# Spreading a hybrid decoder's 32 output-gate units over its three recurrences

### Which function is being tuned?

```python
z = jnp.einsum('bld,de->ble', h, w_in)
qa, ka, va, ga, gk_lr, qb, fb, ib, gb, ua, ub = _split_cols(z)
...
oa, s_gla_new = _gated_linear_recurrence(...)
oa = _rmsnorm(oa, gla_norm_w) * jax.nn.silu(ga.reshape(B, L, GLA_HEADS, GLA_DV).astype(f32))
...
ob, s_hgrn_new = _gated_linear_recurrence(...)
ob = _rmsnorm(ob, hgrn_norm_w) * jax.nn.sigmoid(gb.reshape(B, L, HGRN_HEADS, HGRN_DV).astype(f32))
ya = jnp.einsum('ble,ed->bld', oa.reshape(B, L, GLA_V).astype(h.dtype), w_proj_a)
yb = jnp.einsum('ble,ed->bld', ob.reshape(B, L, HGRN_V).astype(h.dtype), w_proj_b)
merged = jax.nn.sigmoid(ua) * ya + jax.nn.sigmoid(ub) * yb
```

### What was edited?

The 32 gate units are placed anew. Eight of the HGRN2 gate units ("early", for the second group of HGRN2 heads) go into the first recurrence, beside the modulation's projections, which now fill eight steps whole instead of sixteen by halves. The 16 GLA units follow, twelve in the second recurrence and four in the third, and the last eight HGRN2 units ("late") end in the third. Each of the two later recurrences has four steps without a filler. An early unit's tanh is written straight to its place in `ob` and worked on there, and its matmuls use bank 7 alone, which the modulation uses too, so that both wait for the copy or tanh of what was there before. The order of the weight quads follows the new order of use.

```diff
@@ -67,12 +67,13 @@
 AX = mybir.AxisListType.X
 
 
-Q_ADA = [0, 1, 2, 3, 8, 9, 10, 11, 12, 13, 14, 15]
+Q_ADA = [0, 1, 2, 3, 8, 9, 10, 12, 13, 14, 15, 16]
 Q_QA, Q_KA, Q_VA = 4, 5, 6
-Q_H = [(18, 17, 16), (23, 22, 21)]
-Q_G = [19, 20, 24, 25]
+Q_H = [(19, 18, 17), (24, 23, 22)]
+Q_G = [20, 21, 25, 11]
 Q_P, Q_O, NLOAD = 26, 42, 44
 NQ = 36
+AT = list(range(11)) + [25] + list(range(11, 25))
 
 
 def columns(widths):
@@ -430,15 +431,19 @@
 
 
 
-        UNITS = [(Q_G[m // 4], m, hf, False) for m in range(8) for hf in range(2)]
-        for c in range(16):
-            m, hf = c // 4, c % 2
-            UNITS.append((Q_G[2], m, hf, False) if c % 4 >= 2 else (Q_G[3], 4 + m, hf, True))
+        UNITS = [(Q_G[3], 4 + m, hf, "early") for m in range(4) for hf in range(2)]
+        UNITS += [(Q_G[m // 4], m, hf, "gla") for m in range(8) for hf in range(2)]
+        UNITS += [(Q_G[2], m, hf, "late") for m in range(4) for hf in range(2)]
+        NEARLY, NGLA = 8, 16
 
         def gate_unit(n):
-            q, m, hf, before = UNITS[n]
+            q, m, hf, kind = UNITS[n]
             lo, hi = halves[hf]
-            return q, m, lo, min(hi, SEQ), (7, 5)[n % 2]
+            return q, m, lo, min(hi, SEQ), 7 if kind == "early" else (7, 5)[n % 2]
+
+        def gla_units(n):
+
+            return min(max(n - NEARLY, 0), NGLA)
 
 
         def mod_rows(n):
@@ -459,7 +464,15 @@
         ORDER = [x for k in range(4 * len(MERGE)) for x in [("P", k)] + decode.get(k, [])]
 
 
-        FILL = [[("mod", 8 + c) for c in range(16)], [("gate", c) for c in range(16)], [("gate", 16 + c) for c in range(16)]]
+        def spread(pattern, gate, mod=4):
+
+            out = []
+            for kind in pattern:
+                out.append((kind, {"m": mod, "g": gate, "-": None}[kind]))
+                gate, mod = gate + (kind == "g"), mod + (kind == "m")
+            return out
+
+        FILL = [spread("mmgmggmggmgggmmm", 0), spread("ggg-ggg-ggg-ggg-", NEARLY), spread("gggg--gggggggg--", NEARLY + 12)]
 
         LN0, LN1 = 0, 24
 
@@ -563,23 +576,26 @@
         def gate_tanh(act, n):
             q, m, lo, hi, bank = gate_unit(n)
             act.wait_ge(s_g1, n + 1)
-            since(act, s_g5, min(n - 1, 16))
-            since(act, s_g3, n - 1)
-            act.activation(gb[:, n % 2, :], ps[:, bank, 0:HALF], ACT.Tanh, scale=0.5).then_inc(s_g2, 1)
+            if n >= NEARLY:
+                since(act, s_g5, gla_units(n - 1))
+                since(act, s_g3, n - 1)
+            dst = gb[:, n % 2, :] if n >= NEARLY else ob[:, m, lo:lo + HALF]
+            act.activation(dst, ps[:, bank, 0:HALF], ACT.Tanh, scale=0.5).then_inc(s_g2, 1)
 
         def gate_value(dve, n):
             q, m, lo, hi, bank = gate_unit(n)
-            g, half, before = gb[:, n % 2, :], UNITS[n][2], UNITS[n][3]
+            g, half, kind = gb[:, n % 2, :], UNITS[n][2], UNITS[n][3]
             dve.wait_ge(s_g2, n + 1)
-            if n < 16:
+            if kind == "gla":
                 dve.scalar_tensor_tensor(out=g, in0=g, scalar=1.0, in1=ps[:, bank, 0:HALF],
                                          op0=ALU.add, op1=ALU.mult).then_inc(s_g3, 1)
                 return
             o = ob[:, m, lo:hi]
             if half:
-                dve.tensor_scalar(gdec[:, 8 + m, :], g[:, hi - lo:HALF], 1.0, None, ALU.add)
-            if before:
-                dve.tensor_scalar(o, g[:, 0:hi - lo], 1.0, None, ALU.add).then_inc(s_g3, 1)
+                tail = ob[:, m, hi:hi + DEC] if kind == "early" else g[:, hi - lo:HALF]
+                dve.tensor_scalar(gdec[:, 8 + m, :], tail, 1.0, None, ALU.add)
+            if kind == "early":
+                dve.tensor_scalar(o, o, 1.0, None, ALU.add).then_inc(s_g3, 1)
             else:
                 dve.scalar_tensor_tensor(out=o, in0=g[:, 0:hi - lo], scalar=1.0, in1=o, op0=ALU.add, op1=ALU.mult).then_inc(s_g3, 1)
 
@@ -594,7 +610,7 @@
         def filled(gi, c):
 
             what, n = FILL[gi][c]
-            return n if what == "gate" else None
+            return n if what == "g" else None
 
         def src(buf, pair):
             return buf[:, pair // 2 % 4, pair % 2 * 256:(pair % 2 + 1) * 256]
@@ -661,13 +677,13 @@
             copy_kd(base)
             for c in range(17):
                 even = c % 2 == 0 and 2 <= c <= 12
-                if gi == 0 and c % 2 == 0 and c:
-                    copy_rows(3 + c // 2)
+                if c and FILL[gi][c - 1][0] == "m":
+                    copy_rows(FILL[gi][c - 1][1])
                 if c:
                     square(base + c - 1)
                 if c >= 2 and gi < 2:
                     take_o(base + c - 2)
-                if c and gi:
+                if c and filled(gi, c - 1) is not None:
                     gate_tanh(act, filled(gi, c - 1))
                 if c:
                     scale(base + c - 1)
@@ -712,7 +728,7 @@
             sp.dma_start(gk2[:, :], wgk2).then_inc(s_small, 16)
 
             def load(q, slot):
-                return sp.dma_start(W[:, slot * 4096:(slot + 1) * 4096], wq[q if q < Q_P + KC else q - KC])
+                return sp.dma_start(W[:, slot * 4096:(slot + 1) * 4096], wq[AT[q] if q < Q_P else q if q < Q_P + KC else q - KC])
 
             for q in range(4):
                 load(q, q).then_inc(s_w[q], 16)
@@ -839,21 +855,25 @@
             def gate_proj(n):
                 q, m, lo, hi, bank = gate_unit(n)
                 quad_ready(q)
-                if n == 0:
-                    pe.wait_ge(s_md, 4)
-                since(pe, s_g3, n - 1)
+                if n < NEARLY:
+                    pe.wait_ge(s_mr, 4 + [k for k, u in FILL[0][:FILL[0].index(("g", n))]].count("m"))
+                    since(pe, s_g2, n)
+                else:
+                    if n == NEARLY:
+                        pe.wait_ge(s_md, 4)
+                    pe.wait_ge(s_g3, n - 1)
                 for c in range(KC):
                     mm = pe.matmul(ps[:, bank, 0:HALF], ring[:, q % 4, m % 4, c, :], H[:, c, lo:lo + HALF],
                                    start=(c == 0), stop=(c == KC - 1))
                 mm.then_inc(s_g1, 1)
 
             def fill(what, n):
-                if what == "mod":
-                    half = n % 2
-                    if n > 8 and not half:
-                        mod_turn(n // 2 - 1)
-                    mod_proj(n // 2, range(4 * half, 4 * half + 4))
-                else:
+                if what == "m":
+                    if n > 4:
+                        mod_turn(n - 1)
+                    since(pe, s_g2, [k for k, u in FILL[0][:FILL[0].index(("m", n))]].count("g"))
+                    mod_proj(n, range(KC))
+                elif what == "g":
                     gate_proj(n)
 
 
@@ -1318,12 +1338,13 @@
                 lo, hi = ((0, 1024), (1024, 1536), (1536, 2048))[gi]
                 pool.wait_ge(s_zev, taken(gi, "v"))
                 pool.dma_start(vs_d[:, lo:hi], Vs[:, lo:hi]).then_inc(s_vs[gi], 16)
-                if gi == 1:
+                if gi:
                     pool.wait_ge(s_oc, 16)
                 for c in range(1, 17):
                     root(base + c - 1)
-                    if gi == 1:
-                        gate_apply(pool, filled(gi, c - 1))
+                    n = filled(gi, c - 1)
+                    if n is not None and UNITS[n][3] == "gla":
+                        gate_apply(pool, n)
             pool.wait_ge(s_rec, 3)
             for k in range(3):
                 pool.wait_ge(s_vs[k], 16)
@@ -1536,7 +1557,7 @@
                     dve.wait_ge(s_ot, n + 1)
                     dst = g["out"][:, h * nj + g["first"]:(h + 1) * nj + g["first"], cc * CH:(cc + 1) * CH]
                     o = ps[:, 6, 0:v].rearrange("p (j t) -> p j t", t=CH)
-                    dve.wait_ge(s_g3, 16 + 4 * h + 1 + cc // 2)
+                    dve.wait_ge(s_g3, NEARLY)
                     dve.scalar_tensor_tensor(out=dst[:, 0, :], in0=o[:, 0, :], scalar=halfw[:, 2:3], in1=dst[:, 0, :],
                                              op0=ALU.mult, op1=ALU.mult).then_inc(s_oc, 1)
 
@@ -1550,7 +1571,7 @@
                     if c < 16:
                         mask(base + c)
                         new_state(base + c)
-                    if gi and 1 <= c <= 16:
+                    if 1 <= c <= 16 and filled(gi, c - 1) is not None:
                         gate_value(dve, filled(gi, c - 1))
                     if c % 2 and c <= 11:
                         diffs(8 * gi + (c + 3) // 2)
```

### What did one profiled run look like?

How to read it: one execution, slowest core, us unless ns; L and a number is a source line. 1 busy time by engine, 2 the same in 40 slices (tenths; PEclk the granted TensorE clock), 3 DMA queues, 4 the chain that set the end, 5 groups by cost and what they waited for, 6 DMA issues and landing times.

```text
span 1896.9 us, 25682 instructions
## 1 busy us (share of the span) xinstructions
PE 1684.9 (89%) x8682; PEld 1099.9 (58%) x8682; DVE 612.5 (32%) x1490; ACT 437.5 (23%) x977; POOL 281.5 (15%) x487
## 2 busy tenths in 40 slices
PE   5999789999999999699987869999999999999604
PEld 2854458477857788588877634544444544444303
DVE  1212750586058734100136611111111111111196
ACT  1203651364135433100011211111111111111102
POOL 0000110022001100000000432222222222222200
PEclk8999999999999999899996979999999999999857
DMA  9112541211120197543010548999999999999461
GB/s 398 65 45 103 182 172 45 89 47 50 45 89 3 40 415 282 237 185 134 11 45 1 201 164 334 412 409 402 400 406 412 403 393 399 390 375 382 160 282 45
DMA packets 54955, 410.27 MB, mean 216 GB/s; under 512 B 12819, under 2 KB 16532, under 8 KB 27738
## 3 DMA queue, kind: packets, MB, share of 16 engines
q1 hardware_dynamic: 33970, 365.64, 48.8%
q0 software_dynamic: 19184, 42.58, 5.8%
q10 hardware_dynamic: 1728, 1.05, 0.2%
HBM read 391.78 MB, written 42.07 MB: 229 GB/s over the span
## 4 chain that ended last, share of the span: by engine, by line
PE 67%; DMA 14%; DVE 11%; ACT 5%; issue 2%; POOL 1%; SPq 0%; POOLq 0%; DVEq 0%; ACTq 0%
PE ps L931 11%; PE ps L1078 10%; PE ps L890 9%; DMA arena<-wexp 8%; PE ps L875 7%; PE ps L1083 5%; PE ps L1102 5%; PE ps L961 3%; PE ps L1109 3%; DMA arena<-wq 2%; DVE arena L1495 2%; PE ps L846 2%; ACT arena L605 2%; DMA arena<-yrows 2%; ACT arena L607 2%
## 5 line engine op out<-in xcount | busy, mean ns | idle before, releaser
L1078 PE MATMUL ps<-arena 128*128 128x512 f32 x592 | 263.6, 599 | 9.6 <-DMA arena<-wexp 8.0
L1078 PEld LDWEIGHTS ps<-arena 128*128 128x128 f32 x592 | 110.4, 192 | 149.7 <-issue 149.7
L890 PE MATMUL ps<-Hb,arena 128*128 128x260 f32 x768 | 173.4, 390 | 0.0
L1881 DVE TENSOR_TENSOR arena<-ps,arena 128x256 f32<-128x256 f32 x73 | 26.2, 359 | 426.3 <-ACT arena L1288 426.3
L890 PEld LDWEIGHTS ps<-Hb,arena 128*128 128x128 f32 x768 | 148.8, 194 | 24.1 <-ACT arena L1182 0.7
L1370 POOL DMA_INDIRECT yrows<-arena x72 | 75.5, 1049 | 426.6 <-issue 426.6
L875 PE MATMUL ps<-arena,Hb 128*128 128x512 f32 (+1 forms) x320 | 138.4, 593 | 0.0
L931 PE MATMUL ps<-Hb,arena 128*128 128x260 f32 x512 | 123.4, 396 | 15.2 <-DMA arena<-wq 14.7
L1083 PE MATMUL ps<-arena 128*64 128x256 f32 x1152 | 132.3, 382 | 1.1 <-DMA arena<-wexp 0.6
L1102 PE MATMUL ps<-arena 128*128 128x512 f32 x288 | 129.6, 593 | 0.0
L1890 DVE COPY arena<-ps 128x512 f32<-128x512 f32 x108 | 74.7, 692 | 152.1 <-PE ps L1102 105.8
(11 more groups left out here) (303 smaller groups left out, 2207.9 us busy)
## 6 DMA issues: line engine op xcount, KB each, us to landing
arena<-wexp SPq DMA_DIRECT2D x73, 2048.0 KB, 16.7
arena<-wq SPq DMA_DIRECT2D x44, 2048.0 KB, 8.5
arena<-wexp SPq DMA_DIRECT2D x73, 1024.0 KB, 19.1
arena<-yrows SPq DMA_DIRECT2D x4, 4096.0 KB, 21.6
arena<-st_in SPq DMA_DIRECT2D x8, 1024.0 KB, 10.3
Xb<-vs POOLq DMA_DIRECT2D x16, 512.0 KB, 10.1
st_out<-arena SPq DMA_DIRECT2D x8, 1024.0 KB, 9.6
Xb<-xT SPq DMA_DIRECT2D x2, 2080.0 KB, 17.4
```

What stands on the lines that cost most here:

```text
L890: mm = pe.matmul(ps[:, bank, 0:HALF], ring[:, q % 4, a, c, :], H[:, c, halves[b][0]:halves[b][1]], start=(c == 0), stop=(c == KC - 1))
L1078: mm = pe.matmul(ps[:, 0, :], xe[:, 0, c, :], GU[k % 4][:, c, :], start=(c == 0), stop=(c == KC - 1))
```

### How long did it take before?

| | before |
|---|---|
| median of 3 runs | 1899.87 us (1899.09 to 1901.98) |
| the profiled execution, its own time | 1898.77 us |
| its span in the profile | 1896.9 us |
| PE busy | 1684.9 us (89%) |
| DVE busy | 612.5 us (32%) |
| ACT busy | 437.5 us (23%) |
| POOL busy | 281.5 us (15%) |
| mean granted TensorE clock | 0.949 |
| gate units' matmuls (L846) | 512, 117.5 us |

### What did the forecast say?

The prediction took VectorE's and ScalarE's chain to bound the recurrences' middles, and TensorE's matmuls plus gaps the filled first recurrence. It summed 14 - 2 - 4.5 = +7.5 us to 1907 us, range 1899.5 to 1915.

### What happened to the run time?

The kernel needs nearly the same time, 0.36% more.

The changed kernel takes 1908.24 us (median of 8 runs, 1906.52 to 1910.99); the kernel before, with five more runs to its first three, 1901.31 us (1899.09 to 1904.51). The ratio is 1.0036, 95% interval 1.0025 to 1.0047: 6.9 us slower.

What follows compares the result with a forecast made beforehand.

Steps and rivals of the forecast that it cites:

- eight units need 103.8 us of matmuls without any gap: First recurrence: eight moved-in units, 28.1 us, on TensorE's busy 75.74 us make 103.8 us, 8.2 over its window.
- 6 us of gaps come on top: First recurrence: early units sharing bank 7 with the modulation wait for tanh or row copies; estimated 6 us idle.
- +14: First recurrence: 8.2 us of matmuls over its window and 6 us of idle, taken as +14 us.
- the second gives back 2: Second recurrence: four units leave odd places, only the last place pays, the output then waits for the mask; 2 us won.
- the third 4.5: Third recurrence: loses its last two units, 7.0 us of matmuls, the serial path keeps some; 4.5 us won.
- The mechanism inside the recurrences: Recurrence middles: VectorE's and ScalarE's chain, 12.78 us over two steps, sets the step end; gate units count only at ends.
- The way to the other side: All three recurrences: full clock in the first, smaller gaps, more won in the later ones; about 1895 us; faster 0.08.
- some 4 us come back: First recurrence, other side: its clock rises from 0.96 to full under denser work, returning some 4 us.
- gaps shrink to 3: First recurrence, other side: TensorE's gaps shrink to 3 us.
- the later recurrences give twelve: Second and third recurrences, other side: they give all twelve microseconds that PE-bound ends would.

### Why was the prediction right, and where its terms were not?

**The outcome: slower by 6.9 us, forecast 7.5.** The main cause is the first recurrence, which took eight gate units and grew from 94.9 to 104.5 us in the trace (from its first score matmul on). Work that was nearly free in the middles of the later recurrences landed in one whose slack was smaller than the work: 28 us of matmuls against 19.9 us of idle TensorE. TensorE's own list became the loop, with two steps taking 13.2 to 13.6 us where VectorE's and ScalarE's loop had taken 12.1; the 8.1 us for which TensorE had waited for VectorE's decay factors were gone. With seven eighths of the units' matmuls left out and the clock held at 0.98 by small matmuls in TensorE's waits, two steps took 12.2 us again in three of five cases, the recurrence 99.7 us, and the kernel 1903.76: so at least 4.8 of the 9.6 us come of the units' matmuls in the loop and of what waits for them.

**The rest of the 9.6 us.** It is read from the traces; only the second of its three parts has a run of its own. At the front, two whole modulation projections at places 0 and 1 bring the first Abs 13.2 us after the start instead of 10.6, 2.6 us; it is 13.2 as well with only an eighth of each unit's matmuls, so it comes with the whole projections and not with the gates. ScalarE's order is worth 2.7 us in the trace: that much went when the tanh of a unit was taken ahead of the square and the output copies, so that bank 7 came free sooner; the timed runs could not tell this kernel from the changed one (ratios 1.0040 and 1.0036 to the kernel before). And GpSimd's root stands twice on the chain with 1.46 and 1.05 us, where it had 0.47 in most steps before. These parts overlap, with each other and with the 4.8, and don't add up exactly.

**The first recurrence: eight units need 103.8 us of matmuls without any gap, 6 us of gaps come on top, +14.** The direction held, the size was too large: +9.7 us for the window. The step that failed is the 103.8, which took the 75.7 us of busy time as fixed. Part of it had been run at the lower clock (0.96 over the window): two stretches of the same matmuls took 4.18 and 4.17 us where they take 2.51 at the full clock, 3.3 us in all. With the units in, the clock was 1.00, and the modulation's projections, whole now and not in halves, were busy 15.4 us instead of 17.1. TensorE was busy 97.6 us, 21.9 more and not 28.1. The gaps left were 7.7 us, near the 6 that I gave them.

**The places emptied in the later recurrences: the second gives back 2, the third 4.5.** This failed by more. The windows shrank by 1.3 and 2.3 us, and the projections and the merge behind them grew by 1.8 and 2.65: in all 0.85 us lost where 6.5 were to be won. The mechanism inside the recurrences was right: a place emptied in the middle buys nothing, since the loop there is VectorE's and ScalarE's, and only the last places pay. In the second recurrence the stretch from the first Abs to the last is 63.8 us before and after, and that behind the last Abs fell from 21.8 to 20.7. The run that put 17.5 us of matmuls back into the emptied middle places shows the same: both recurrences were 0.4 us shorter for it, and the kernel's time could not be told apart (ratio to the kernel before 1.0031 and 1.0036). What I left out is the clock. With its work gone TensorE fell to 1.2 GHz: 0.91 over the second recurrence where it had been 1.00, a gate unit of 3.67 us took 4.70, and the merge's first product 6.41 instead of 3.74. In the third recurrence the stretch from the last Abs to the merge fell from 22.4 to 18.6 us, but the middle took 1.4 us longer; with matmuls back in the two places emptied there, 0.9 of it was gone.

So two misses offset each other: 4.3 us too much for the first recurrence and 7.35 too much for what the others give back. That the sum came out near the median is partly luck. The profiled pair differs by 10.7 us, not by 6.9.

**The way to the other side: if the clock rises to full in the first recurrence, some 4 us come back, gaps shrink to 3, and the later recurrences give twelve.** The rise came, 0.96 to 1.00, and gave back the 3.3 us above; but gaps of 7.7 us stayed, and the same units that raised it there had kept it up in the later recurrences, and it fell there.

**What stays open.** Whether holding the clock behind the emptied last places wins time: with small matmuls in them the profiled execution had both following stages back at 1.00, but the six timed runs were not faster (ratio 1.0061 to the kernel before, 1.0041 to 1.0081), and in its trace a wait for a DMA 390 us later took most of the gain away again. A run with the units in the first recurrence and the modulation still in halves was not tried; it would show what the whole projections at the front cost.

### What carries over to other kernels?

Before moving filler work from one serial stage to another, weigh what each place is worth: here a filler beside a loop of other engines cost nothing, so taking it out won nothing, and the stage that received it paid once its idle time was used up. Read the granted clock of both stages, too. Here the fillers had kept TensorE at its full clock for the work around and behind them (1.00 with them, 0.91 to 0.98 without), and busy time read at a clock of 0.96 shrank once the stage was filled. When an experiment takes matmuls away, look at the clock before reading the result: here 24.6 us less work won nothing until the clock was held.

### What did the runs show of the hardware?

GpSimd's root on 128 numbers (L1334, at most 0.63 us and 0.21 at the median in the kernel before) took 1.45 us on the chain of the changed kernel, and ended when VectorE's differences (L1501), which had begun before it, were done: 204.53 + 1.45 = 205.98 against 203.84 + 2.10 = 205.94 us. It did so again at 246.06 us (1.04 us, the differences done at 246.01), and at 257.84 in the run with an eighth of the units' matmuls and small matmuls (1.73 us, the differences done at 257.79). The Trainium skill ("SBUF — State Buffer", section "Who interferes with whom") says that a VectorE instruction with two inputs in SBUF contends with a GpSimd instruction that reads SBUF. The trace fits that, as VectorE's differences have two such inputs each; GpSimd waited here for the end of several of VectorE's instructions, and no run isolates it.

```profile
203.84 2.10 DVE L1501 TENSOR_TENSOR arena<-arena 128x256 f32<-128x256 f32 x6
...
204.53 1.45 POOL L1334 TENSOR_SCALAR tiny<-tiny 128x1 f32<-128x1 f32 x1 [4.74 <-ACT Xb L655]
```
